# One transfer for both experts' weights, expert tokens gathered in three parts, buffers at multiples of 128 bytes

## The chip, the cores and the metric

The kernel runs on one core of a Trainium2 chip. The metric is the device time of one execution in microseconds (us); the median of three runs before the change is 3176.71 us.

## The reference

A sequence of 512 tokens with 1024 features passes through a first block of two layers (feed-forward, a mixer of three kinds of attention, feed-forward) and a second block (dilated attention beside a gated recurrence, then a mixture of experts). All is float32. The change touches the storage of all of them and the work of the last stage:

```python
def swiglu(x, wg, wu, wd):
    return (jax.nn.silu(x @ wg) * (x @ wu)) @ wd

def expert_choice_moe(h, w_router, w_gate, w_up, w_down):
    cap = max(1, CAPACITY_FACTOR * S // N_EXPERTS)          # 64 tokens for each of 16 experts
    aff = jax.nn.softmax(jnp.einsum('bsd,de->bse', h, w_router), axis=-1)
    gate, idx = lax.top_k(aff.transpose(0, 2, 1), cap)
    xin = jax.vmap(lambda hb, ib: hb[ib])(h, idx)
    hid = jax.nn.silu(jnp.einsum('becd,edf->becf', xin, w_gate)) * jnp.einsum('becd,edf->becf', xin, w_up)
    y = jnp.einsum('becf,efd->becd', hid, w_down) * gate[..., None]
    return jnp.zeros_like(h).at[bidx, idx].add(y)
```

## The kernel before

**Storage.** SBUF tensors lie one behind the other in the order of their allocation: x, h, h_lo, ring, mix, const, table, cols, rows, prob, share, probT, sq, rms, small, ones, mask16. All up to and with cols are whole multiples of 128 bytes long, or start at one; cols (360 words) and rows (416 words) have 3104 bytes together, 24 times 128 and 32. Many names are views into these tensors.

**Feed-forward.** Four times, 22 items each: an item is 128 hidden units, 1.5 MB of weights in one of the ring's four slots. Products are taken in parts: weights and inputs are split into a rounded high part and the rest, and each product is three matmuls over 512 tokens, low input by high weights, then two with the high input (L1588 to L1590). A layer's first feed-forward (ffn1) reads its input from `h_hi` and `h_lo`, the second (ffn2) from `x_parts_high`, at prob, and `x_parts_low`, in mix. The loops are otherwise the same; L1599 to L1601 are the products with the down weights. The two first items' first half is in L1350 to L1356.

**Projections.** L1394 (mixers of the first block) and L1553 (second block) run jobs of 24 matmuls, three for each of eight chunks of features; the high parts of their weights, `thirds_hi`, lie at prob. The output projection L1501 does the same with `out_hi`, which lies in mix. The second block's token products in L1553 take 256 columns.

**Experts.** The 16 experts are taken in pairs, and a pair in eight steps of 128 hidden units. A step needs for each expert 1 MB of gate and up weights and 0.5 MB of down weights. Four buffers of two times 1.5 MB are reloaded in turn. SyncE (SP) issues the loads in the order up(0), up(1), down(0), up(2), down(1), up(3), down(2), down(3), each for both experts, up when PE has finished the buffer's up products (`expert_up`), down when it has finished the down products (`y_ready`). The first contents of the buffers are loaded ahead, while the second block ends.

PE's order is written out: `experts_up` of the next step (L1859, first half), the transposition of this step's hidden values (L1889), the second half, then what the step has besides (the scatter of the last pair in step 0, spread and affinities in step 4, a gather chunk), then `experts_down` (L1870). The chosen tokens of an expert are gathered by matmuls with one-hot tiles `CHOICE` (L1809), which VectorE (DVE) makes (L2424). The tokens of the first eight experts, 512 columns, are gathered before the first step, chunk by chunk of features into eight PSUM banks; those of the other eight in eight chunks in the steps that `gathered` lists: four in pair 0, two each in pairs 1 and 2. ScalarE (ACT, L1308) and DVE (L2429) in turn bring each chunk into `XIN`. At the end DVE adds the scattered outputs to x, and x is stored.

## Time and profile before

| | us |
|---|---|
| median of three runs | 3176.71 (3176.26 to 3177.25) |
| the profiled execution's own time | 3176.03 |
| its span in the trace | 3174.2 |
| PE busy | 2973.4 (94%) |
| DVE, POOL, ACT busy | 1777.7, 1139.2, 914.8 |
| weights moved on SP's queue | 408.02 MB, 33.3% of 16 engines' span |

The span is one execution on the chip. A busy PE is not PE at its peak, since matmuls are pipelined and their ends are modelled; so the pace of a loop is read from the starts of the same instruction, not from durations. Idle time of an engine that isn't the bound costs nothing. The shares hold for the whole span, which has stages with different bounds.

### The profile page before, as it was taken

The numbers are of one execution on the slowest core, as the hardware profiler recorded it, in microseconds if no ns is written. First come the engines' busy times: TensorE is split into PE (matmuls) and PEld (weight loads), VectorE is DVE, ScalarE is ACT, GpSimd is POOL, SyncE is SP. The second block draws the span as 40 slices with busy tenths as digits, with TensorE's granted clock in tenths as the row PEclk, the third lists the DMA queues.
The fourth block names the chain that finished last, engine by engine and source line by source line (L and its number), as shares of the span: only waits on it lengthen the run. The fifth ranks groups of instructions, "written<-read, shape, count | busy, mean of one in ns | idle before, by whom it ended". The sixth has DMA issues, their size and how long they took to land.

```text
span 3174.2 us, 42627 instructions
## 1 busy us (share of the span) xinstructions
PE 2973.4 (94%) x16332; PEld 2247.8 (71%) x16332; DVE 1777.7 (56%) x2497; ACT 914.8 (29%) x1656; POOL 1139.2 (36%) x662
## 2 busy tenths in 40 slices
PE   6999999999999999999999999999998577999888
PEld 5888867667888878887676778887796466554444
DVE  6766654756666676667357666557536975111111
ACT  3222231543222232223225422223235651111111
POOL 4444344445444434442444544343443550000000
PEclk9999999999999999999999999999999788999999
DMA  5222222003222222222210132222230003999998
GB/s 188 92 99 99 80 80 80 1 21 120 100 94 85 100 94 88 96 99 80 99 41 2 46 119 96 99 99 77 100 120 1 20 1 159 390 417 417 417 417 353
DMA packets 58468, 411.46 MB, mean 130 GB/s; under 512 B 6480, under 2 KB 6736, under 8 KB 25424
## 3 DMA queue, kind: packets, MB, share of 16 engines
q1 hardware_dynamic: 58176, 408.02, 33.3%
q8 instruction: 103, 1.69, 0.2%
q0 software_dynamic: 144, 1.38, 0.1%
q14 instruction: 45, 0.37, 0.0%
HBM read 407.28 MB, written 2.10 MB: 129 GB/s over the span
## 4 chain that ended last, share of the span: by engine, by line
PE 77%; DVE 9%; DMA 7%; ACT 3%; issue 3%; SPq 1%; DVEq 0%; ACTq 0%
PE banks L1590 9%; PE banks L1589 9%; PE banks L1588 9%; PE banks L1394 6%; DMA experts<-moe_w 6%; PE banks L1553 5%; PE banks L1599 5%; PE banks L1600 5%; PE banks L1601 5%; PE banks L1859 4%; PE banks L1501 3%; PE banks L1637 3%; PE banks L1870 2%; PE banks L1665 2%; PE banks L1650 2%
## 5 line engine op out<-in xcount | busy, mean ns | idle before, releaser
L761 POOL TENSOR_TENSOR ffn_parts<-ring,ffn_parts 128x2048 fp32r<-128x2048 f32 x88 | 407.7, 4633 | 739.4 <-ACT ffn_parts L857 739.4
L2131 DVE SCALAR_TENSOR_TENSOR x<-banks,x 128x512 f32<-128x512 f32 x704 | 473.2, 690 | 302.6 <-PE banks L1601 302.2
L1859 PE MATMUL banks<-experts,mix 128*64 128x256 f32 x2048 | 256.3, 394 | 32.7 <-DMA experts<-moe_w 32.7
L1588 PE MATMUL banks<-x_parts_low,ffn_parts 128*128 128x512 f32 x672 | 264.5, 394 | 0.0
L1590 PE MATMUL banks<-x_parts_high,ffn_parts 128*128 128x512 f32 x672 | 264.4, 393 | 0.0
L1589 PE MATMUL banks<-x_parts_high,ffn_parts 128*128 128x512 f32 x672 | 264.3, 393 | 0.0
L1588 PE MATMUL banks<-h_lo,ffn_parts 128*128 128x512 f32 x672 | 262.4, 391 | 0.0
L1590 PE MATMUL banks<-h_hi,ffn_parts 128*128 128x512 f32 x672 | 261.6, 389 | 0.0
L1589 PE MATMUL banks<-h_hi,ffn_parts 128*128 128x512 f32 x672 | 261.6, 389 | 0.0
L857 ACT ACTIVATE ffn_parts<-ring 128x2048 fp32r<-128x2048 f32 x88 | 168.6, 1916 | 295.9 <-PE banks L1590 289.7
L766 POOL TENSOR_TENSOR ffn_parts<-ring,ffn_parts 128x1024 fp32r<-128x1024 f32 x88 | 212.7, 2417 | 104.6 <-ACT ffn_parts L861 104.6
L1859 PEld LDWEIGHTS banks<-experts,mix 128*64 128x64 f32 x2048 | 144.0, 141 | 140.7 <-DMA experts<-moe_w 49.1
L2455 DVE SCALAR_TENSOR_TENSOR late<-banks,late 128x128 f32<-128x128 f32 x64 | 22.3, 349 | 290.6 <-ACT late L1321 290.6
L930 ACT ACTIVATE mix<-mix 128x512 f32<-128x512 f32 x88 | 55.6, 632 | 444.7 <-DVE mix L2116 444.7
L861 ACT ACTIVATE ffn_parts<-ring 128x1024 fp32r<-128x1024 f32 x88 | 93.4, 1062 | 304.6 <-PE banks L1601 304.6
L983 ACT ACTIVATE probs<-banks,small 128x256 f32<-128x256 f32 (+4 forms) x256 | 120.5, 478 | 147.5 <-DVE small L2193 147.3
L1599 PE MATMUL banks<-ffn_parts 128*128 128x512 f32 x352 | 139.2, 395 | 8.9 <-issue 4.7
L1589 PEld LDWEIGHTS banks<-x_parts_high,ffn_parts 128*128 128x128 f32 x672 | 126.2, 188 | 29.6 <-issue 0.5
L1588 PEld LDWEIGHTS banks<-x_parts_low,ffn_parts 128*128 128x128 f32 x672 | 126.2, 188 | 29.5 <-issue 0.5
L1590 PEld LDWEIGHTS banks<-x_parts_high,ffn_parts 128*128 128x128 f32 x672 | 126.3, 188 | 28.5
L1599 PE MATMUL banks<-ffn_hidden,ffn_parts 128*128 128x512 f32 x352 | 138.5, 393 | 7.7 <-issue 4.4
L1588 PEld LDWEIGHTS banks<-h_lo,ffn_parts 128*128 128x128 f32 x672 | 126.2, 188 | 26.7 <-issue 0.5
(382 smaller groups left out, 6501.9 us busy)
## 6 DMA issues: line engine op xcount, KB each, us to landing
ring<-ffn_w SPq DMA_DIRECT2D x88, 1536.0 KB, 6.5
experts<-moe_w SPq DMA_DIRECT2D x128, 1024.0 KB, 19.2
experts<-moe_w SPq DMA_DIRECT2D x128, 512.0 KB, 18.2
ring<-mix_w SPq DMA_DIRECT2D x24, 1536.0 KB, 6.5
ring<-second_w SPq DMA_DIRECT2D x16, 1536.0 KB, 6.5
x<-x_in SPq DMA_DIRECT2D x8, 256.0 KB, 7.6
out<-x SPq DMA_DIRECT2D x8, 256.0 KB, 2.4
table<-const_in POOLq DMA_DIRECT2D x1, 1344.0 KB, 10.2
```

Source lines behind the costliest of these rows:

```text
L761: pool.tensor_tensor(s[:, 1], w, s[:, 0].bitcast(F32), ALU.subtract).then_inc(up_split, 1)
L766: pool.tensor_tensor(s[:, 1], w, s[:, 0].bitcast(F32), ALU.subtract).then_inc(down_split, 1)
L857: act.activation(W_UP[:, n % 2, 0], ring[:, (base + n) % SLOTS, 0:2048], ACT.Copy).then_inc(w_high, 1)
L1394: last = mm(bank[n % 4][0:j["rows"], 0:j["n"]], w, r, start=k == 0, stop=k == len(j["terms"]) - 1)
L1553: last = mm(o, w, r, start=k == 0, stop=k == len(j["terms"]) - 1)
L1588: mm(bank[n % 2 + 2 * a], w[:, 0, a, k], lo[:, k], start=k == 0, stop=False)
L1589: mm(bank[n % 2 + 2 * a], w[:, 0, a, k], hi[:, k], start=False, stop=False)
L1590: last = mm(bank[n % 2 + 2 * a], w[:, 1, a, k], hi[:, k], start=False, stop=k == KC - 1)
L1599: mm(bank[4 + q % 4], w[:, 0, P * q:P * q + P], g[:, 1], start=True, stop=False)
L1600: mm(bank[4 + q % 4], w[:, 0, P * q:P * q + P], g[:, 0], start=False, stop=False)
L1859: last = mm(o, XIN[:, k, P * p + 64 * e:P * p + 64 * e + 64], w[:, k], start=k == 0, stop=k == KC - 1, skip_group_check=True)
L2131: V.scalar_tensor_tensor(x[:, q], bank[4 + q % 4], scale, x[:, q], ALU.mult, ALU.add).then_inc(down_used, c.one(down_used))
```

## The change

Three edits in one.

*Addresses.* `rows` becomes 24 words longer, so that cols and rows together have 800 words, 25 times 128 bytes; prob and all that is allocated behind it move by 96 bytes. SPREAD moves from word 72 of cols to word 80.

*Transfers.* Three of the four buffers become contiguous pairs (two in the ring, one in mix), and the weights in memory are stored accordingly: for each step, each partition has the up weights of both experts side by side, then the down weights of both. One DMA brings both experts' up weights (2 MB), another both down weights (1 MB). The fourth buffer, in table and h, is still loaded in two each. `CHOICE` and the squares of the last norm move from mix to prob to make room.

*Gathers.* The columns are gathered in three parts: 0 to 255 before the first step, 256 to 511 in the eight steps of pair 0, 512 to 1023 in eight steps of pairs 1 to 3.

```diff
+SPREAD_AT = COL_DK + 1
...
-N_ROWS = ROW_OUT + H_DK + 32
+N_ROWS = ROW_OUT + H_DK + 56
...
-    CHOICE = [rounded(f"choice{i}", b, at, 1024) for i, (b, at) in enumerate((("mix", 11264), ("mix", 12288), ("mix", 13312), ("h", ITEM)))]
+    CHOICE = [rounded(f"choice{i}", b, at, 1024) for i, (b, at) in enumerate((("prob", 0), ("prob", 1024), ("prob", 2048), ("h", ITEM)))]
...
-    SQUARES3, SQ_SUM3 = [mix[:, 12288 + T * n:12800 + T * n] for n in range(3)], mix[:, 13824:14336]
+    last_squares = nc.alloc_sbuf_tensor_at("last_squares", [P, 4 * T], F32, offset=place["prob"]).ap().rearrange("p (b n) -> p b n", b=4)
+    SQUARES3, SQ_SUM3 = [last_squares[:, n] for n in range(3)], last_squares[:, 3]
...
-    MOE_AT = [("ring", (first_moe + s) % SLOTS * ITEM) for s in range(SLOTS)] + [("table", 0), ("prob", 0), ("h", 0), ("mix", 8192)]
-    MOE_SLOT = [nc.alloc_sbuf_tensor_at(f"experts{n}", [P, ITEM], F32, offset=place[b] + 4 * at).ap()
-                for n, (b, at) in enumerate(MOE_AT)]
+    assert first_moe % SLOTS == 0
+    MOE_PAIR = [nc.alloc_sbuf_tensor_at(f"experts{n}", [P, 2 * ITEM], F32, offset=place[b] + 4 * at).ap()
+                for n, (b, at) in enumerate((("ring", 0), ("ring", 2 * ITEM), ("mix", 8192)))]
+    MOE_APART = [nc.alloc_sbuf_tensor_at(f"expert_{b}", [P, ITEM], F32, offset=place[b]).ap() for b in ("table", "h")]
+    EXPERT_UP = [[t[:, 2048 * e:2048 * e + 2048] for e in range(2)] for t in MOE_PAIR] + [[t[:, 0:2048] for t in MOE_APART]]
+    EXPERT_DOWN = [[t[:, 4096 + 1024 * e:5120 + 1024 * e] for e in range(2)] for t in MOE_PAIR] + [[t[:, 2048:ITEM] for t in MOE_APART]]
+    EXPERT_LANDED = [16, 16, 16, 32]
...
-    assert place["rows"] == place["cols"] + 4 * N_COLS and COL_N2 + KC + T <= N_COLS + N_ROWS
-    SPREAD = rounded("spread", "cols", COL_N2 + KC, T)
-
-    gathered = lambda p, n: {(0, 1): 0, (0, 3): 1, (0, 5): 2, (0, 7): 3, (1, 3): 4, (1, 6): 5, (2, 3): 6, (2, 6): 7}.get((p, n))
+    assert place["rows"] == place["cols"] + 4 * N_COLS and SPREAD_AT + T <= N_COLS + N_ROWS
+    SPREAD = rounded("spread", "cols", SPREAD_AT, T)
+
+    GATHERS = [(0, 256), (256, 512), (512, 1024)]
+    LATER = {(0, n): (1, n) for n in range(KC)}
+    LATER.update({at: (2, q) for q, at in enumerate(((1, 2), (1, 5), (1, 7), (2, 2), (2, 5), (2, 7), (3, 2), (3, 5)))})
+    gathered = lambda p, n: LATER.get((p, n))
...
+        def up_loads(j, src):
+            if j < len(MOE_PAIR):
+                sp.dma_start(MOE_PAIR[j][:, 0:4096], src[:, 0:4096]).then_inc(up_in[j], 16)
+            else:
+                for e in range(2):
+                    sp.dma_start(EXPERT_UP[j][e], src[:, 2048 * e:2048 * e + 2048]).then_inc(up_in[j], 16)
...
+        for j in range(2):
             for r in (2 * j, 2 * j + 1):
...
+                sp.wait_ge(*released[base_moe + r - SLOTS])
+            up_loads(j, moe_w[j])
+            down_loads(j, moe_w[j])
+        sp.wait_ge(head_scaled, H_HEADS)
+        sp.dma_start(EXPERT_UP[3][0], moe_w[3][:, 0:2048]).then_inc(up_in[3], 16)
+        sp.dma_start(EXPERT_DOWN[3][0], moe_w[3][:, 4096:5120]).then_inc(down_in[3], 16)
+        sp.wait_ge(*released[-1])
+        up_loads(2, moe_w[2])
+        down_loads(2, moe_w[2])
+        sp.dma_start(EXPERT_UP[3][1], moe_w[3][:, 2048:4096]).then_inc(up_in[3], 16)
+        sp.dma_start(EXPERT_DOWN[3][1], moe_w[3][:, 5120:6144]).then_inc(down_in[3], 16)
...
                 sp.wait_ge(expert_up, i * STEPS + (j + 1 - STEPS))
-                loads(i, j, UP, up_in)
+                up_loads(j, weights_of(i, j))
...
-                    loads(i, j - 1, DOWN, down_in)
...
-            act.activation(XIN[:, q, 512 * s:512 * s + 512], bank[5 if s else q], ACT.Copy, scale=col(COL_N2 + q)).then_inc(gather_act, 1)
+            c0, c1 = GATHERS[s]
+            act.activation(XIN[:, q, c0:c1], bank[5 if s else q][:, 0:c1 - c0], ACT.Copy, scale=col(COL_N2 + q)).then_inc(gather_act, 1)
...
         def gather(q, i, s, o):
+            c0, c1 = GATHERS[s]
             for part, H in enumerate((HTOK_HI, HTOK_LO)):
-                last = mm(o, H[:, i, P * q:P * q + P], CHOICE[i][:, 512 * s:512 * s + 512], start=i + part == 0, stop=i + part == NT)
+                last = mm(o[:, 0:c1 - c0], H[:, i, P * q:P * q + P], CHOICE[i][:, c0:c1], start=i + part == 0, stop=i + part == NT)
...
-        def gather_chunk(q):
-            pe.wait_ge(choice_ready, 2 * NT)
-            if q:
-                pe.wait_ge((gather_act, gather_dve)[(q - 1) % 2], KC // 2 + (q - 1) // 2 + 1)
+        def gather_chunk(s, q):
+            pe.wait_ge(choice_ready, (s + 1) * NT)
+            before, q0 = (s, q - 1) if q else (s - 1, KC - 1)
+            pe.wait_ge((gather_act, gather_dve)[q0 % 2], KC // 2 * before + q0 // 2 + 1)
             for i in range(NT):
-                last = gather(q, i, 1, bank[5])
+                last = gather(q, i, s, bank[5])
             last.then_inc(gather_ready, 1)
...
-                pe.wait_ge(up_in[n % 4], c.next(up_in[n % 4], 32))
+                pe.wait_ge(up_in[n % 4], c.next(up_in[n % 4], EXPERT_LANDED[n % 4]))
...
-                    slot = (2 * n + e) % MOE_SLOTS
                     half = slice(64 * e, 64 * e + 64)
-                    w = MOE_SLOT[slot][:, 0:2048].rearrange("p (a k n) -> p k a n", a=2, k=KC)
+                    w = EXPERT_UP[n % 4][e].rearrange("p (a k n) -> p k a n", a=2, k=KC)
...
-                    w = MOE_SLOT[(2 * n + e) % MOE_SLOTS][:, 2048 + 512 * s:2560 + 512 * s]
+                    w = EXPERT_DOWN[n % 4][e][:, 512 * s:512 * s + 512]
...
-        iota = cst(C_IOTA, CAP).unsqueeze(1).to_broadcast([P, N_EXPERTS // 2, CAP])
-        for s in range(2):
+        for c0, c1 in GATHERS:
+            e0, e1 = c0 // CAP, c1 // CAP
+            iota = cst(C_IOTA, CAP).unsqueeze(1).to_broadcast([P, e1 - e0, CAP])
             for i in range(NT):
-                V.tensor_tensor(CHOICE[i][:, 512 * s:512 * s + 512].rearrange("p (e n) -> p e n", e=N_EXPERTS // 2),
-                                SLOT[:, i, 8 * s:8 * s + 8].unsqueeze(2).to_broadcast([P, N_EXPERTS // 2, CAP]), iota,
+                V.tensor_tensor(CHOICE[i][:, c0:c1].rearrange("p (e n) -> p e n", e=e1 - e0),
+                                SLOT[:, i, e0:e1].unsqueeze(2).to_broadcast([P, e1 - e0, CAP]), iota,
                                 ALU.is_equal).then_inc(choice_ready, 1)
...
-    moe_w = np.ascontiguousarray(moe_w.reshape(PAIRS_OF_EXPERTS, 2, MOE_ITEMS, P, ITEM).transpose(0, 2, 1, 3, 4)).reshape(-1, P, ITEM)
+    moe_w = moe_w.reshape(PAIRS_OF_EXPERTS, 2, MOE_ITEMS, P, ITEM).transpose(0, 2, 3, 1, 4)
+    moe_w = np.concatenate([moe_w[..., :2048].reshape(-1, P, 4096), moe_w[..., 2048:].reshape(-1, P, 2048)], axis=2)
```

SP's loop over the reloads, from its start, before; `experts_82` and `experts_83` are the two halves of the first buffer, ISA rows write the source's address:

```order
L660 ISA [waits expert_up]
L660 DMA experts_82<-moe_w 128x2048
L660 ISA
L660 DMA experts_83<-moe_w 128x2048
L674 REGISTER_ALU
L660 ISA [waits expert_up]
L660 DMA experts_84<-moe_w 128x2048
L660 ISA
L660 DMA experts_85<-moe_w 128x2048
L660 ISA [waits y_ready]
L660 DMA experts_82<-moe_w 128x1024
L660 ISA
```

The same place now, where `experts_83` is the whole first buffer:

```order
L664 ISA [waits expert_up]
L664 DMA experts_83<-moe_w 128x4096
L694 REGISTER_ALU
L664 ISA [waits expert_up]
L664 DMA experts_84<-moe_w 128x4096
L671 ISA [waits y_ready]
L671 DMA experts_83<-moe_w 128x2048
L694 REGISTER_ALU
```

Each pair of DMAs has become one of twice the width, under the same waits.

PE at the end of the first step of pair 0, before: the last matmul of the up products of step 1, the down products of step 0, then the up products of step 2:

```order
L1859 MATMUL banks<-experts_85,mix 64x256
L1870 MATMUL banks<-experts_82,hidden_turned 64x512 [waits down_in0,hid_copied]
L1870 MATMUL banks<-experts_83,hidden_turned 64x512
L1870 MATMUL banks<-experts_82,hidden_turned 64x512
L1870 MATMUL banks<-experts_83,hidden_turned 64x512
L1859 MATMUL banks<-experts_86,mix 64x256 [waits up_in2]
```

And now, where `experts_84` is the second buffer:

```order
L1880 MATMUL banks<-experts_84,mix 64x256 x8
L1831 MATMUL banks<-choice_64,h_lo 128x256 [waits gather_dve,choice_ready]
L1831 MATMUL banks<-choice_64,tokens_lo 128x256
L1831 MATMUL banks<-choice_65,h_lo 128x256
L1831 MATMUL banks<-choice_65,tokens_lo 128x256
L1831 MATMUL banks<-choice_66,h_lo 128x256
L1831 MATMUL banks<-choice_66,tokens_lo 128x256
L1831 MATMUL banks<-choice_67,h_lo 128x256
L1831 MATMUL banks<-choice_67,tokens_lo 128x256
L1891 MATMUL banks<-experts_83,hidden_turned 64x512 [waits down_in0,hid_copied]
L1891 MATMUL banks<-experts_83,hidden_turned 64x512 x3
L1880 MATMUL banks<-experts_85,mix 64x256 [waits up_in2]
```

A chunk of eight matmuls over 256 columns has come between the up products of step 1 and the down products of step 0; before, this step had none and every other step of pair 0 had one over 512 columns.

## Rows read from the trace of the kernel before

**Rows 1.** The page: span, then PE and GB/s in 40 equal slices.
```profile
span 3174.2 us, 42627 instructions
...
PE   6999999999999999999999999999998577999888
...
GB/s 188 92 99 99 80 80 80 1 21 120 100 94 85 100 94 88 96 99 80 99 41 2 46 119 96 99 99 77 100 120 1 20 1 159 390 417 417 417 417 353
```

**Rows 2.** The page: the chain that ended last, shares by line.
```profile
PE banks L1590 9%; PE banks L1589 9%; PE banks L1588 9%; PE banks L1394 6%; DMA experts<-moe_w 6%; PE banks L1553 5%; PE banks L1599 5%; PE banks L1600 5%; PE banks L1601 5%; PE banks L1859 4%; PE banks L1501 3%; PE banks L1637 3%; PE banks L1870 2%; PE banks L1665 2%; PE banks L1650 2%
```

**Rows 3.** L1588 by source: ns, first and last start; first ffn1, then ffn2.
```profile
L1588 PE MATMUL banks<-h_lo,ffn_parts x288: 389/389/390, 1165.8 to 1453.4; 128*128 128x512 f32 x144
...
L1588 PE MATMUL banks<-x_parts_low,ffn_parts x288: 389/393/393, 1881.7 to 2173.7; 128*128 128x512 f32 x144
```

**Rows 4.** Timeline of PE (start, duration): L1394, then L1501, layer 0.
```profile
409.75 0.40 PE L1394 MATMUL banks<-h_lo,thirds_hi 128*128 128x512 f32 x1
...
414.62 0.40 PE L1394 MATMUL banks<-h_lo,thirds_hi 128*128 128x512 f32 x1
...
708.65 0.39 PE L1501 MATMUL banks<-h_lo,out_hi 128*128 128x512 f32 x1
...
711.41 0.39 PE L1501 MATMUL banks<-h_lo,out_hi 128*128 128x512 f32 x1
...
712.54 0.39 PE L1501 MATMUL banks<-h_hi,out_hi 128*128 128x512 f32 x1
...
740.42 0.39 PE L1501 MATMUL banks<-h_hi,out_hi 128*128 128x512 f32 x1
```

**Rows 5.** Timeline of all engines, from the first choice to the first reload.
```profile
2679.05 4.91 DVE L2424 TENSOR_TENSOR choice<-small,const 128x512 fp32r<-128x512 f32 x8
...
2679.89 0.77 PE L1809 MATMUL banks<-choice,h_lo 128*128 128x512 f32 x1 [1.13 <-DVE choice L2424]
...
2696.07 1.30 PE L1859 MATMUL banks<-experts,mix 128*64 128x256 f32 x10
...
2701.07 0.88 SPq L660 DMA_DIRECT2D experts<-moe_w  x2
```

**Rows 6.** L1553 by source, the form with 256 columns.
```profile
L1553 PE MATMUL banks<-ring_lo,h_hi x192: 279/283/387, 2325.3 to 2393.6; 128*128 128x256 f32 x192
```

**Rows 7.** Windows: length, busy us by engine, granted clock, DMA share, GB/s.
```profile
2680.00:2700.00 20.00, 20.00 (x99) 15.56 (x99) 6.96 (x11) 2.76 (x4) 0.00 (x0) 0.92 0.00 1
2700.00:2710.00 10.00, 9.46 (x75) 5.36 (x76) 1.18 (x5) 2.57 (x5) 0.00 (x0) 1.00 0.79 288
2800.00:2880.00 80.00, 79.79 (x526) 42.70 (x526) 17.95 (x36) 10.96 (x29) 0.00 (x0) 1.00 1.02 417
2960.00:3040.00 80.00, 70.70 (x483) 36.52 (x479) 10.81 (x27) 9.33 (x26) 0.00 (x0) 0.98 1.02 417
```

**Rows 8.** L1889 by source, one a step: early steps, then late ones.
```profile
L1889 PE MATMUL banks<-const,late x27: 327/329/332, 2703.1 to 2884.9; 128*128 128x128 f32 x27
...
L1889 PE MATMUL banks<-const,late x28: 327/329/477, 2955.1 to 3157.2; 128*128 128x128 f32 x28
```

**Rows 9.** Waits from 2880 us on: total, times, longest.
```profile
PE banks L1859 <- DMA experts<-moe_w: 32.5, 14, 5.0
```

**Rows 10.** Windows: two with 4 KB rows alone in flight, two with 8 KB.
```profile
2760.10:2762.80 2.70, 2.70 (x12) 1.65 (x10) 1.85 (x4) 0.37 (x1) 0.00 (x0) 1.00 1.03 410
2820.80:2823.20 2.40, 2.40 (x20) 1.26 (x18) 0.56 (x2) 0.00 (x0) 0.00 (x0) 1.00 1.03 410
2917.20:2923.20 6.00, 2.66 (x16) 0.95 (x14) 0.35 (x1) 0.37 (x1) 0.00 (x0) 0.90 1.02 423
2948.00:2953.40 5.40, 3.37 (x24) 1.48 (x22) 0.35 (x1) 0.37 (x1) 0.00 (x0) 1.00 1.01 422
```

**Rows 11.** Windows inside a lone ring load, rows of 12 KB.
```profile
1350.40:1354.20 3.80, 3.80 (x19) 3.14 (x18) 1.38 (x2) 0.63 (x1) 0.00 (x0) 1.00 0.81 330
2101.96:2105.90 3.94, 3.94 (x19) 3.20 (x18) 1.39 (x2) 0.63 (x1) 0.00 (x0) 1.00 0.93 356
```

More of the change, by code:

```diff
@@ L650, in _ @@
             load(base_second + r, second_w[r])
-        UP, DOWN, STEPS = slice(0, 2048), slice(2048, ITEM), MOE_SLOTS // 2
-        def first_loads(j, part, landed):
-            for r in (2 * j, 2 * j + 1):
-                sp.dma_start(MOE_SLOT[r][:, part], moe_w[r][:, part]).then_inc(landed[j], 16)
-        def loads(i, j, part, landed):
-            for r in (2 * j, 2 * j + 1):
-                src = moe_w[bass.ds(i * MOE_SLOTS + r, 1)].rearrange("a p n -> (a p) n")
-                sp.dma_start(MOE_SLOT[r][:, part], src[:, part]).then_inc(landed[j], 16)
@@ L662, in _ @@
-        for j in range(STEPS):
-            if j < SLOTS // 2:
-                for r in (2 * j, 2 * j + 1):
-                    sp.wait_ge(*released[base_moe + r - SLOTS])
-            elif j == SLOTS // 2:
-                sp.wait_ge(head_scaled, H_HEADS)
-            else:
-                sp.wait_ge(*released[-1])
-            first_loads(j, UP, up_in)
-            first_loads(j, DOWN, down_in)
+        STEPS = MOE_SLOTS // 2
+        def up_loads(j, src):
[4 more added lines that the diff above has]
+                    sp.dma_start(EXPERT_UP[j][e], src[:, 2048 * e:2048 * e + 2048]).then_inc(up_in[j], 16)
@@ new lines, in down_loads, with weights_of @@
+        def down_loads(j, src):
+            if j < len(MOE_PAIR):
+                sp.dma_start(MOE_PAIR[j][:, 4096:6144], src[:, 4096:6144]).then_inc(down_in[j], 16)
+            else:
+                for e in range(2):
+                    sp.dma_start(EXPERT_DOWN[j][e], src[:, 4096 + 1024 * e:5120 + 1024 * e]).then_inc(down_in[j], 16)
+        def weights_of(i, j):
+            return moe_w[bass.ds(i * STEPS + j, 1)].rearrange("a p n -> (a p) n")
+        for j in range(2):
+            for r in (2 * j, 2 * j + 1):
+                sp.wait_ge(*released[base_moe + r - SLOTS])
+            up_loads(j, moe_w[j])
+            down_loads(j, moe_w[j])
@@ L674, in _ @@
                 sp.wait_ge(expert_up, i * STEPS + (j + 1 - STEPS))
-                loads(i, j, UP, up_in)
+                up_loads(j, weights_of(i, j))
                 if j:
                     sp.wait_ge(y_ready, i * STEPS + (j - STEPS))
-                    loads(i, j - 1, DOWN, down_in)
+                    down_loads(j - 1, weights_of(i, j - 1))
             sp.wait_ge(y_ready, i * STEPS)
-            loads(i, STEPS - 1, DOWN, down_in)
+            down_loads(STEPS - 1, weights_of(i, STEPS - 1))
         for q in range(KC):
@@ L1328, in _ @@
                     act.activation(SPREAD, bank[7], ACT.Copy).then_inc(spread_copied, 1)
-                q = gathered(p, n)
-                if q is not None and q % 2 == 0:
-                    gathered_even(1, q)
+                later = gathered(p, n)
+                if later is not None and later[1] % 2 == 0:
+                    gathered_even(*later)
         pair_outputs(PAIRS_OF_EXPERTS - 1)
@@ L1833, in scatter @@
             copied = [q for (a, n), q in [((a, n), gathered(a, n)) for a in range(p + 1) for n in range(EXPERT_STEPS)] if q is not None]
-            pe.wait_ge(gather_act, KC // 2 + len([q for q in copied if q % 2 == 0]))
-            pe.wait_ge(gather_dve, KC // 2 + len([q for q in copied if q % 2]))
+            pe.wait_ge(gather_act, KC // 2 + len([q for _, q in copied if q % 2 == 0]))
+            pe.wait_ge(gather_dve, KC // 2 + len([q for _, q in copied if q % 2]))
             for q in range(KC):
@@ L1900, in _ @@
                 if gathered(p, n) is not None:
-                    gather_chunk(gathered(p, n))
+                    gather_chunk(*gathered(p, n))
                 experts_down(n)
@@ L2461, in _ @@
                     moe_affinities(p + 1)
-                q = gathered(p, n)
-                if q is not None and q % 2:
-                    gathered_odd(1, q)
+                later = gathered(p, n)
+                if later is not None and later[1] % 2:
+                    gathered_odd(*later)
         moe_outputs(PAIRS_OF_EXPERTS - 1)
```

5 lines of the change are left out of this document (3 added, 2 removed).

## The prediction

> **What bounds the kernel now.** I read the page first: the busy shares in 40 slices and the chain that ended last. Up to slice 33, TensorE (PE) is busy nine tenths or more in nearly every slice while the DMA moves some 100 GB/s; from slice 35 on the rate stands at 417 GB/s and PE falls back to eight tenths [rows 1]. The chain agrees: the lines with the large shares are matmuls of the two feed-forward blocks (L1588 to L1601) and of the projections (L1394, L1553), and one transfer, the experts' weights, has 6% [rows 2]. So there are two kernels in one: a long part that runs at PE's pace, and an expert stage that runs at the pace of the DMA. The three edits of the change must be priced in different parts.
>
> In the expert stage the windows show DMA share 1.02 and 417 GB/s both where PE is busy all the time and where it is busy 88% [rows 7]. PE's waits for expert weights all fall behind 2880 us, 32.5 us in total [rows 9]. Before that PE works off the lead of four full buffers: the transposition of each step (L1889, one a step) comes every (2884.9 - 2703.1) / 26 = 6.99 us early on, and every (3157.2 - 2955.1) / 27 = 7.49 us later [rows 8]. The later figure is the DMA's pace, 3.146 MB a step. Hence the end of the kernel is set by when the stream of reloads starts, 2701.07 us [rows 5], and by how long 60 steps of weights take. PE's 94% for the whole span says nothing about this stage.
>
> **Part 1, addresses.** Everything allocated behind `rows` (prob, share, probT, sq, rms, small, ones, mask16) starts 32 bytes past a multiple of 128, since cols and rows together have 776 words; 24 more words make 800, and all of it starts at multiples of 128. Who reads it on the path? ffn2 reads its normed input `x_parts_high` from prob, where ffn1 reads `h_hi` from h. The two loops are otherwise alike, and both keep PE full. The same 288 matmuls of L1588, with all that lies between, take 1453.4 - 1165.8 = 287.6 us in ffn1 and 2173.7 - 1881.7 = 292.0 us in ffn2 [rows 3]. That is 4.4 us in 18 items of a layer's 22, 0.24 us an item; over 44 items of ffn2, 10.7 us. I take 10.3 (the first item of a layer is partly set by its start).
>
> The projections have their weights' high parts (`thirds_hi`) in prob. In L1394 seven triplets of matmuls take 414.62 - 409.75 = 4.87 us, 232 ns a matmul; L1501, whose weights lie in mix, at a multiple of 128, takes (740.42 - 712.54) / 123 = 227 ns in a long run, but behind a pause (711.41 - 708.65) / 12 = 230 ns [rows 4]. The quick pace thus comes only after a dozen matmuls without a break, and the projections run in jobs of 24 with a break between most. There are 256 + 144 + 48 triplets that read `thirds_hi` (L1394, L1553, L1350 to L1356). At 15 ns a triplet that is 6.7 us at most; I take 2.5, for half of each job at the old pace and some of the rest lost to breaks, with 0 and 6 as bounds. Part 1: 12.8 us, between 0 (the address was not the reason) and 16.7.
>
> **Part 2, the first gather.** The loads of all four buffers have landed by 2680, and the DMA stands still from there to 2700, 0.00 of its time [rows 7]. What it waits for is PE: the first gather, 64 matmuls over 512 columns, from 2679.89 to 2696.07, then the first expert product, which frees the first buffer [rows 5]. The change gathers 256 columns there. The granted clock is 0.92 on average over 2680 to 2700 [rows 7]: some 3.2 us at the lower level of 1.2 GHz behind an idle PE, then 2.4 GHz. A matmul of this kind over 256 columns takes (2393.6 - 2325.3) / 191 / 3 = 0.119 us at the upper level [rows 6], 0.24 at half the clock: 13 in the first 3.2 us, and 51 x 0.119 = 6.1 us. So 9.3 us instead of 16.2. The first choice tile is also half as wide, and VectorE writes eight of 512 in 4.91 us [rows 5], so PE starts some 0.3 earlier: 7.2 us, between 6 and 8. The evictions of the gathered columns are halved too and stay behind PE. The last choice tiles now come behind eight small ones, done some 5.3 us after 2679.05, before VectorE is wanted for its first eviction.
>
> The columns 256 to 511 move into the first pair of experts, one chunk a step, and those from 512 on into pairs 1 to 3. The loop gets 64 x 0.119 = 7.6 us more PE work and, as an allowance of mine, 3 us for eight more switches between gather and expert products. It is spread over four pairs: 10.6 / 32 = 0.33 us a step, 6.99 becomes 7.32 us, still under the DMA's pace of 7.4 (below). That is what hides it: PE is ahead by the buffers, and the 32.5 us it waits later [rows 9] shrink. If that cover failed the price would be the excess over the DMA's pace. At the very start, where the buffers were just filled, the last DMA of the first round waits for the fourth step's down product, about 0.4 us longer than the queue lasts: I count 0.4 against the change.
>
> **Part 3, larger transfers.** In three of four steps both experts' weights come in one DMA with rows of 16 and 8 KB, instead of two with rows of 8 and 4 KB. Bytes and buffers are the same; SP issues fewer DMAs, but it isn't late now. The price is in the rows' own rate. In stretches where only 4 KB rows are in flight the DMA moves 410 GB/s, where only 8 KB rows are, 422 to 423 [rows 10]. Over 16 engines that is 160 ns a row of 4 KB and 310 ns a row of 8 KB: 150 ns for 4 KB and about 9 ns for being a row. A row of 16 KB should take 9 + 4 x 150 = 611 ns. A step has 16 rows of each size on an engine, 16 x (310 + 160) = 7.52 us, as [rows 8] shows; with pairs, 8 x (611 + 310) = 7.37. That saves 0.15 us in 45 of the 60 reloaded steps, 6.8 us. Bounds: no row of 16 KB is in this trace. 9 us if also half the completions go; 0 if long rows are cut in the queue; and below nothing by the lone ring loads with rows of 12 KB, which move 330 / 0.81 = 407 and 356 / 0.93 = 383 GB/s while busy [rows 11]. Those loads are alone and pay for their start and end, so I go by the saturated rows. Nobody can hide this term: the DMA is the bound.
>
> The first loads change order (mix, then the second half of the fourth buffer, both behind the last projection job), but all of them land by 2680, before PE asks. The squares of the last norm move to prob at the same cost. SPREAD moves to a multiple of 64; the scatter that reads it lies in the DMA-bound stage, except the last one, where VectorE's additions are slower. All of this I cost at nothing.
>
> **Sum.** 10.3 + 2.5 + 7.2 - 0.4 + 6.8 = 26.4 us. The profiled execution took 3176.0 us (span 3174.2), so 3149.6; the median of the runs is 0.7 higher: 3150 us.
>
> Two pages of the Trainium skill speak against terms of this sum. "Advanced Engine Details and Errata", section Memory Cachelines, has SBUF in lines of 16 bytes; a start 32 bytes off covers the same number of lines, so by it part 1 would bring nothing. The 287.6 against 292.0 us [rows 3] don't agree with it, unless the place and not the address makes the difference. "DMA: Bandwidth & Descriptors", section Why small descriptors are slow, gives a fixed cost of about 3 cycles a packet, an estimate of 3.5 ns at that page's 850 MHz; by it part 3 would be 16 x 3.5 x 45 ns = 2.5 us and the time 3154. The 9 ns worked out above are against it.
>
> **Rivals.**
> - *The address is not the reason.* All slow operands lie in one corner of SBUF as well as off the multiple of 128; if the corner or the neighbours' traffic slows them, part 1 is 0: 3163 us. For: no tensor of that corner is read by a long run of matmuls at a good address. Also, runs of 256 columns with the operand in prob are not slower. Against: the quick pace is the same 227 ns for h and mix, two different places.
> - *Long rows are cut or gain nothing*: part 3 is 0, 3157 us. For: no row of 16 KB was seen. Against: the step from 4 to 8 KB.
> - *The gathers in the loop become the bound.* If a step of pairs 0 to 3 takes 7.6 us instead of 7.32, PE starves the DMA by 0.2 us in 32 steps and part 2 is given back: 3157. Against: 32.5 us of waits to spend.
> - *Slower than before: long rows run like the lone ring loads.* At 383 GB/s a paired step takes 8.21 us, 0.69 more, x 45 = 31 us, less the 19.6 of the other parts: 3188. It decides from 395 GB/s down. Against: 8 KB rows in a full queue already run at 422.
>
> **How the numbers follow.** The sum as it stands: 65 in 100, with its own range of 3144 to 3156. The address is not the reason: 13. Rows gain nothing: 11. Gathers bind: 5. Slower: 3. More than the sum (all of the 6.7 us of projections, and smaller reads of prob and sq in the attention): 3. The range reaches to the two cases at 3157 and leaves out 3163 and 3188 and what lies below: 3142 to 3159. A measurement of this kernel can tell about 0.2%, 6 us, from no change. All cases but one gain more: faster 0.94, the same 0.03 (two cases at once), slower 0.03.
>
> **What the profile of the changed kernel would show.** Part 1: 288 matmuls of L1588's successor in ffn2 take the 287.6 us of ffn1; if still 292, the address was not the reason. Part 2: the gather ends some 9 us after it starts, the first reload is issued about 4.6 us behind that, and the DMA share stays above 1.0 from there on; a dip in pairs 0 to 3 shows PE as the bound. Part 3: 425 to 430 GB/s in stretches of paired transfers, some 450 us from the first reload's issue to the last transposition instead of 456 [rows 5, 8]. A rate under 395 would turn the result. The sum is wrong if a part of the projections' gain turns up in waits of ScalarE or VectorE, which I didn't follow job by job.

## The result

The changed kernel takes 3161.43 us (median of 5, 3161.38 to 3165.75); the kernel before, run beside it, 3177.25. The ratio is 0.9952 with a 95% interval of 0.994 to 0.9963: faster by 15.8 us, or 0.5%. The forecast was 3150, 26.7 us below the median of 3176.71 that it started from, with a range of 3142 to 3159. The direction held, the size did not: two fifths of the gain are missing. The profiled execution of the changed kernel took 3165.75 us, 4.3 above its median; 2.9 us of that lie in the attention of the second layer, between the projections and ffn2, a stretch that takes between 208.4 and 211.7 us in the traces here, and 211.5 and 208.7 in two executions of this same kernel; so times below are compared stretch by stretch.

The page of the changed kernel, span, PE and GB/s in 40 slices, answers to [rows 1]:

```profile
span 3164.0 us, 42500 instructions
...
PE   6999999999999999999999999999998567999988
...
GB/s 182 99 99 99 80 78 82 2 5 136 95 86 98 100 82 98 99 99 64 95 62 2 41 120 100 90 89 97 80 120 21 21 1 160 378 423 423 423 423 349
```

The four full slices of the expert stage run at 423 GB/s instead of 417. In the long part ahead of it PE's digits are the same but for one, and nothing can be read from them: there one has to ask for single lines.

L1609, the low input by the high weights, for the same 288 matmuls as in [rows 3] (ns of one, first and last start), first ffn1, then ffn2:

```profile
L1609 PE MATMUL banks<-h_lo,ffn_parts x288: 389/389/389, 1164.7 to 1452.4; 128*128 128x512 f32 x144
...
L1609 PE MATMUL banks<-x_parts_low,ffn_parts x288: 388/388/393, 1884.4 to 2174.3; 128*128 128x512 f32 x144
```

ffn1 takes 1452.4 - 1164.7 = 287.7 us as before. ffn2 takes 2174.3 - 1884.4 = 289.9: 292.0 has become neither 287.6 nor stayed, but lies halfway. An item takes 16.45 us now; it was 16.56, and in ffn1 it is 16.32.

The projections of the second block, L1553 before and L1574 now, the form with `thirds_hi`, before:

```profile
L1553 PE MATMUL banks<-h_lo,thirds_hi x144: 392/392/801, 2215.4 to 2323.5; 128*128 128x512 f32 x144
```

and in the changed kernel:

```profile
L1574 PE MATMUL banks<-h_lo,thirds_hi x144: 392/393/794, 2215.8 to 2324.5; 128*128 128x512 f32 x144
```

2323.5 - 2215.4 = 108.1 us before, 108.7 now. The projections have not become quicker at all; here they are slower by 0.6 us.

The start of the expert stage in the changed kernel, a timeline (start, duration): the first choices, the first gather, the first expert product, the first reload, as in [rows 5]:

```profile
2679.56 5.18 DVE L2446 TENSOR_TENSOR choice<-small,const 128x256 fp32r<-128x256 f32 x12
...
2680.13 0.55 PE L1831 MATMUL banks<-choice,h_lo 128*128 128x256 f32 x1 [0.87 <-DVE choice L2446]
...
2689.70 0.44 PE L1880 MATMUL banks<-experts,mix 128*64 128x256 f32 x2
...
2694.69 0.34 SPq L664 DMA_DIRECT2D experts<-moe_w  x1
```

From the first gather to the first expert product 9.6 us pass; it was 2696.07 - 2679.89 = 16.2 [rows 5]. The reload follows 5.0 us behind, as it did.

Windows of the changed kernel (length, busy us of the engines, granted clock, DMA share, GB/s), answering to [rows 7]:

```profile
2680.00:2700.00 20.00, 19.34 (x145) 15.91 (x145) 7.48 (x19) 3.82 (x7) 0.00 (x0) 0.89 0.22 78
2700.00:2710.00 10.00, 10.00 (x73) 5.35 (x73) 1.09 (x3) 1.38 (x4) 0.00 (x0) 1.00 0.99 396
2800.00:2880.00 80.00, 80.00 (x523) 43.12 (x521) 17.76 (x36) 10.90 (x28) 0.00 (x0) 1.00 1.01 423
2960.00:3040.00 80.00, 67.96 (x445) 34.72 (x445) 10.09 (x23) 8.40 (x24) 0.00 (x0) 0.94 1.01 424
```

The DMA share stays at 1.01, with a small dip right behind the start (396 GB/s in 2700 to 2710), and no dip after that in the pairs where the gathers were added. PE's waits for expert weights from 2880 us on (total, times, longest) have shrunk from 32.5 us [rows 9] to

```profile
PE banks L1880 <- DMA experts<-moe_w: 15.7, 6, 4.1
```

All 64 transpositions, one a step (ns, first and last start), before:

```profile
L1889 PE MATMUL banks<-const,late x64: 327/329/477, 2703.1 to 3161.1; 128*128 128x128 f32 x64
```

and now:

```profile
L1910 PE MATMUL banks<-const,late x64: 327/329/476, 2696.8 to 3150.4; 128*128 128x128 f32 x64
```

From the first to the last, 3161.1 - 2703.1 = 458.0 us have become 3150.4 - 2696.8 = 453.6. Between kernels with the same transfers into the same buffer addresses this stretch varies by 1.7 us (451.9 to 453.6 in six traces with paired transfers).

| where | predicted, us | found in the two traces, us |
|---|---|---|
| ffn2, 44 items | -10.3 | 44 x (16.56 - 16.45) = -4.8 |
| projections | -2.5 (0 to -6) | +1.2 (0.0 and +0.1 in the layers, +1.1 in the second block with its token products) |
| first gather | -7.2 | -6.6 |
| steps of the expert stage | -6.8 + 0.4 | -4.4 |
| between the last token product and the first gather | 0 | -1.3 |
| sum | -26.4 | -15.9, beside -15.8 measured |

So the missing ten us are nearly all in part 1, the addresses.

### The profile page after: what moved, and what is told of

The parts are those of the page before. It is cut to its first block, busy times and chain, and to the rows that moved or that the text cites. A ratio compares the mean times of both kernels' runs of the same rounds, so it can differ in the third digit from the quotient of the medians.

```text
span 3164.0 us, 42500 instructions
## 1 busy us (share of the span) xinstructions
PE 2973.6 (94%) x16396; PEld 2253.4 (71%) x16396; DVE 1780.5 (56%) x2505; ACT 914.9 (29%) x1660; POOL 1138.3 (36%) x662
## 4 chain that ended last, share of the span: by engine, by line
PE 81%; DVE 8%; DMA 5%; ACT 3%; issue 3%; SPq 0%; DVEq 0%; ACTq 0%
PE banks L1611 10%; PE banks L1610 10%; PE banks L1609 10%; PE banks L1415 7%; PE banks L1880 5%; PE banks L1574 5%; PE banks L1620 5%; PE banks L1621 5%; PE banks L1622 5%; DMA experts<-moe_w 3%; PE banks L1522 3%; PE banks L1658 3%; PE banks L1891 3%; PE banks L1686 2%; PE banks L1671 2%
## 5 line engine op out<-in xcount | busy, mean ns | idle before, releaser
L1609 PE MATMUL banks<-h_lo,ffn_parts 128*128 128x512 f32 x672 | 262.2, 390 | 0.0
L1609 PE MATMUL banks<-x_parts_low,ffn_parts 128*128 128x512 f32 x672 | 261.8, 390 | 0.0
L1880 PE MATMUL banks<-experts,mix 128*64 128x256 f32 x1536 | 191.4, 393 | 15.7 <-DMA experts<-moe_w 15.7
L1880 PEld LDWEIGHTS banks<-experts,mix 128*64 128x64 f32 x1536 | 107.9, 140 | 94.9 <-issue 25.2
L1609 PEld LDWEIGHTS banks<-x_parts_low,ffn_parts 128*128 128x128 f32 x672 | 126.1, 188 | 28.1 <-issue 0.5
L1610 PEld LDWEIGHTS banks<-h_hi,ffn_parts 128*128 128x128 f32 x672 | 126.1, 188 | 26.6 <-issue 0.5
```

The costliest lines, as they stand in the source:

```text
L1609: mm(bank[n % 2 + 2 * a], w[:, 0, a, k], lo[:, k], start=k == 0, stop=False)
L1610: mm(bank[n % 2 + 2 * a], w[:, 0, a, k], hi[:, k], start=False, stop=False)
L1880: last = mm(o, XIN[:, k, P * p + 64 * e:P * p + 64 * e + 64], w[:, k], start=k == 0, stop=k == KC - 1, skip_group_check=True)
```

## Experiments

Two theories were open on part 1. The changed kernel's program puts x, h, h_lo, ring and mix, the operands that the quick loops read, at addresses that are 128 past a multiple of 256 (x starts at 16512). prob, which was 160 past one before the change, now starts at a multiple of 256 exactly. **Phase:** what counts is not a round address but that the operands of a loop agree with one another modulo 256 or more. **Place:** what is left of the cost belongs to where prob lies in SBUF.

### 32 words more behind rows

```diff
-N_ROWS = ROW_OUT + H_DK + 56
+N_ROWS = ROW_OUT + H_DK + 88
```

> The changed kernel with 32 more words behind rows, so that prob and all behind it start at 128 past a multiple of 256 (and of 1024), as h, h_lo, ring and mix do; in the changed kernel prob starts at a multiple of 256. Nothing else is changed. Theory A (phase): the matmuls keep their quick pace only if all their operands start at the same address modulo some power of two above 128. Then an item of ffn2 takes 16.32 us instead of 16.45, 44 x 0.13 = 5.7 us less, and the projections' triplets come down from 700 ns towards 681, up to 448 x 0.019 = 8.5 us less: 3161.4 - 5.7 - (0 to 8.5) = 3147 to 3156. Theory B (place): what is left of the cost in ffn2 comes from the place of prob in SBUF. Then an item of ffn2 stays at 16.45 us, the triplets at 700 ns, and the time at 3161.

Measured: 3150.98 us, ratio to before 0.9919 (0.9905 to 0.9932). ffn2 and the second block's projections of this kernel, by source:

```profile
L1609 PE MATMUL banks<-x_parts_low,ffn_parts x288: 389/389/389, 1872.7 to 2160.3; 128*128 128x512 f32 x144
...
L1574 PE MATMUL banks<-h_lo,thirds_hi x144: 387/389/799, 2203.0 to 2309.3; 128*128 128x512 f32 x144
```

ffn2 takes 2160.3 - 1872.7 = 287.6 us, the time of ffn1 to the tenth. The projections take 106.3 us, 2.4 less than in the changed kernel. 128 bytes more, at the same end of SBUF, bring what the prediction had counted for part 1. Place falls as the explanation, phase stands.

### 96 words more

```diff
-N_ROWS = ROW_OUT + H_DK + 56
+N_ROWS = ROW_OUT + H_DK + 152
```

> The changed kernel with 96 more words behind rows: prob starts at 128 past a multiple of 256, but at 384 past a multiple of 512, where h, h_lo, ring and mix start at 128 past one. Theory A with a modulus of 256: as in the run with 32 words, 16.32 us for an item of ffn2, 3147 to 3156. Theory A with a modulus of 512 or more: ffn2 stays near 16.45 us and the time at 3159 to 3162. Theory B (place): 16.45 us and 3161 too; the run with 32 words tells these two apart.

Measured: 3147.62 us, 0.9905 (0.989 to 0.992), not to be told apart from the run with 32 words.

```profile
L1609 PE MATMUL banks<-x_parts_low,ffn_parts x288: 389/389/389, 1879.2 to 2166.8; 128*128 128x512 f32 x144
...
L1574 PE MATMUL banks<-h_lo,thirds_hi x144: 387/389/799, 2209.6 to 2315.9; 128*128 128x512 f32 x144
```

287.6 and 106.3 us again: it is enough to agree modulo 256; 384 against 128 modulo 512 costs nothing.

### h moved instead of prob

```diff
+    sb("pad_h", 32)
     h = sb("h", KC * T).rearrange("p (k t) -> p k t", k=KC)
+    sb("pad_behind_h", 32)
...
-N_ROWS = ROW_OUT + H_DK + 56
+N_ROWS = ROW_OUT + H_DK + 88
```

> The kernel of the run with 32 more words (all matmul operands at 128 past a multiple of 256), with 32 words of padding ahead of h and 32 behind it: h, in a far corner of SBUF from prob, starts at a multiple of 256, all else stays at 128 past one. Theory A (phase modulo 256, wherever the tensor lies): ffn1, which reads h_hi beside h_lo and weights in mix, takes 16.45 us an item instead of 16.32, 44 x 0.13 = 5.7 us more; ffn2 stays at 16.32; the projections, which read h too, go from 228 ns a matmul back to about 233, up to 8 us more; 3151 + 6 to 14 = 3157 to 3165. Theory B (the place of prob, not the address): nothing changes, 16.32 us for both and 3151.

Measured: 3152.72 us, 0.9921 (0.9906 to 0.9936). By source, ffn1, ffn2, and the projections:

```profile
L1611 PE MATMUL banks<-h_lo,ffn_parts x288: 388/388/393, 1160.3 to 1450.1; 128*128 128x512 f32 x144
...
L1611 PE MATMUL banks<-x_parts_low,ffn_parts x288: 389/389/389, 1878.8 to 2166.5; 128*128 128x512 f32 x144
...
L1576 PE MATMUL banks<-h_lo,thirds_hi x144: 388/388/793, 2207.8 to 2314.7; 128*128 128x512 f32 x144
```

Now ffn1 takes 1450.1 - 1160.3 = 289.8 us and ffn2 287.7: the cost has gone to the loop that reads the odd tensor, in another corner of SBUF. That is what phase said and place excluded. The total was expected 4 us higher, though. The projections rose only to 106.9 us, not 108.7: not every mixture of phases costs alike. And the expert stage got shorter:

```profile
L1912 PE MATMUL banks<-const,late x64: 327/328/476, 2687.3 to 3138.1; 128*128 128x128 f32 x64
```

3138.1 - 2687.3 = 450.8 us instead of 453.4 in the run with 32 words, 1.1 below the shortest of the six traces named above. No theory had said that; h is one of the buffers that the weights are loaded into, and the next run follows it.

### All but prob moved

```diff
+    sb("first_pad", 32)
     x = sb("x", KC * T).rearrange("p (k t) -> p k t", k=KC)
```

> The changed kernel with 32 words of padding ahead of x, the first tensor: prob starts at 128 past a multiple of 256, and h, h_lo, ring and mix at a multiple of 256, the reverse of the changed kernel. Theory A1 (what counts is that the operands agree with one another modulo 256): ffn1 16.32 us an item, ffn2 16.45, the projections at 233 ns, 3161 as the changed kernel. Theory A2 (128 past a multiple of 256 is itself the good address): now h, h_lo and mix are all at the bad one, so ffn1 is slowed too, to 16.45 or more, and the time goes to 3167 or above.

Measured: 3158.62 us, 0.994 (0.9925 to 0.9955). By source, ffn1 and ffn2:

```profile
L1610 PE MATMUL banks<-h_lo,ffn_parts x288: 389/389/389, 1164.3 to 1451.9; 128*128 128x512 f32 x144
...
L1610 PE MATMUL banks<-x_parts_low,ffn_parts x288: 388/388/393, 1884.9 to 2174.8; 128*128 128x512 f32 x144
```

287.6 and 289.9 us, as in the changed kernel. The addresses are the reverse of it, the times the same: it is agreement that counts, and neither 0 nor 128 past a multiple of 256 is better for the matmuls. The total is 2.8 us below the changed kernel's, which the intervals don't separate; but in the trace the expert stage is shorter; a window of it and the transpositions:

```profile
2800.00:2880.00 80.00, 80.00 (x521) 43.06 (x519) 17.88 (x36) 10.89 (x28) 0.00 (x0) 1.00 1.01 428
```

```profile
L1911 PE MATMUL banks<-const,late x64: 327/328/476, 2696.9 to 3145.3; 128*128 128x128 f32 x64
```

428 GB/s where the changed kernel had 423, and 3145.3 - 2696.9 = 448.4 us instead of 453.6, with the same DMAs and rows. The only thing that differs for them is that all buffers of weights start 128 bytes further, at multiples of 256.

### 64 past a multiple of 256

```diff
-N_ROWS = ROW_OUT + H_DK + 56
+N_ROWS = ROW_OUT + H_DK + 72
```

> The changed kernel with 16 more words behind rows: prob starts at 64 past a multiple of 256, 64 off from h, h_lo, ring and mix; before it was 32 off, in the changed kernel 128 off. Theory A1: any difference modulo 256 costs; between 16.45 us for an item of ffn2 (128 off) and 16.56 (32 off), and 3161 to 3167. If the cost were one of alignment to 64 bytes alone, as a step, the item would be 16.45 and the time 3161; if it grows as the difference shrinks below 128, nearer to 16.5.

Measured: 3167.88 us, 0.9971 (0.9961 to 0.998).

```profile
L1609 PE MATMUL banks<-x_parts_low,ffn_parts x288: 388/398/400, 1883.9 to 2178.2; 128*128 128x512 f32 x144
...
L1574 PE MATMUL banks<-h_lo,thirds_hi x144: 388/394/793, 2221.4 to 2328.4; 128*128 128x512 f32 x144
```

2178.2 - 1883.9 = 294.3 us in ffn2, 16.69 an item: outside what was expected, and dearer than both 32 off (292.0) and 128 off (289.9). In the projections it is the other way round: 2328.4 - 2221.4 = 107.0 us, against 108.1 (32 off) and 108.7 (128 off). So the cost is no simple function of the offset, and for one loop half measures can be worse than none.

### The addresses alone, as the change has them

```diff
-N_ROWS = ROW_OUT + H_DK + 32
+N_ROWS = ROW_OUT + H_DK + 56
...
-    SPREAD = rounded("spread", "cols", COL_N2 + KC, T)
+    SPREAD = rounded("spread", "cols", SPREAD_AT, T)
```

> The kernel before with the first edit alone: rows 24 words longer and SPREAD at word 80; transfers and gathers as before. If the terms add, as the two traces say: ffn2 -2.16 us in each of two layers, the projections 0, the expert stage as before, so 4.3 us less than before, 3172 to 3173. By the prediction's own term it would be 12.8 less, 3164. If the alignment also helps the experts' stage, a gap from the first reload to the last transposition shorter than 460 us would show it.

Measured: 3172.39 us, 0.999 (0.9981 to 0.9999).

```profile
L1589 PE MATMUL banks<-x_parts_low,ffn_parts x288: 388/388/392, 1875.7 to 2165.6; 128*128 128x512 f32 x144
```

289.9 us in ffn2, as in the changed kernel. Alone, the first edit brings 4.6 us by the medians (0.3 to 6.0 by the interval), where the prediction had 12.8. The expectation had named one more sign, a shorter expert stage, and it is there:

```profile
2800.00:2880.00 80.00, 79.48 (x532) 42.37 (x533) 17.28 (x36) 11.34 (x30) 0.00 (x0) 1.00 1.02 419
```

```profile
L1890 PE MATMUL banks<-const,late x64: 327/328/477, 2695.2 to 3151.6; 128*128 128x128 f32 x64
```

419 GB/s instead of 417, and 3151.6 - 2695.2 = 456.4 us instead of 458.0, with the transfers of the kernel before. In that kernel prob is the start of one of the eight buffers of weights, and here it starts at a multiple of 256.

### The addresses alone, agreeing modulo 256

```diff
-N_ROWS = ROW_OUT + H_DK + 32
+N_ROWS = ROW_OUT + H_DK + 88
...
-    SPREAD = rounded("spread", "cols", COL_N2 + KC, T)
+    SPREAD = rounded("spread", "cols", SPREAD_AT, T)
```

> The kernel before with addresses changed alone, prob and all behind it at 128 past a multiple of 256 like the other operands; transfers and gathers as before. The prediction's part 1 was 12.8 us. If the operands' agreement is its whole cause: 2 x 4.8 us in ffn2 and 3 to 6 in the projections and second block, 3177 - (12.6 to 15.6) = 3161 to 3164. If the change's other edits were needed for it, less than 10: above 3167.

Measured: 3164.79 us, 0.9967 (0.9955 to 0.9979).

```profile
L1589 PE MATMUL banks<-x_parts_low,ffn_parts x288: 389/389/389, 1870.7 to 2158.3; 128*128 128x512 f32 x144
...
L1554 PE MATMUL banks<-h_lo,thirds_hi x144: 387/389/799, 2201.0 to 2307.3; 128*128 128x512 f32 x144
```

2158.3 - 1870.7 = 287.6 and 106.3 us. The medians differ by 11.6 us, a little less than the 12.6 expected at least, which lies within the interval of the measurement (6.7 to 14.3). So the prediction's 12.8 was about the price of the disagreement, but the change did not remove the disagreement.

### The pairs split again

```diff
-                sp.dma_start(MOE_PAIR[j][:, 0:4096], src[:, 0:4096]).then_inc(up_in[j], 16)
+                for e in range(2):
+                    sp.dma_start(MOE_PAIR[j][:, 2048 * e:2048 * e + 2048], src[:, 2048 * e:2048 * e + 2048]).then_inc(up_in[j], 16)
...
-    EXPERT_LANDED = [16, 16, 16, 32]
+    EXPERT_LANDED = [32, 32, 32, 32]
```

and the same for the down weights.

> The changed kernel with the paired transfers split: each expert's up and down weights of the three paired buffers come in a DMA of their own, to the same places, rows of 8 and 4 KB as before the change. Addresses and gathers stay as changed. Theory: the saving of the third edit is in the rows' rate, 457 - 452 us from the first to the last packet plus 0.4 at the start, 5.3 us, which goes back: 3166 to 3167, and 417 GB/s instead of 423. Rival: the rate came from the addresses or the order in the queue, not from the rows; then 423 GB/s stays, and 3161.

Measured: 3169.56 us, 0.9973 (0.9962 to 0.9984). A window and the transpositions:

```profile
2800.00:2880.00 80.00, 80.00 (x525) 43.13 (x521) 17.90 (x36) 11.27 (x29) 0.00 (x0) 1.00 1.02 416
```

```profile
L1913 PE MATMUL banks<-const,late x64: 327/328/476, 2695.4 to 3154.7; 128*128 128x128 f32 x64
```

416 GB/s, and 3154.7 - 2695.4 = 459.3 us, 5.7 more than the changed kernel: the whole saving of the third edit (4.4 in the two traces above), and it is in the rows. Each engine has 45 x 16 = 720 rows more to move, 5.7 us / 720 = 7.9 ns a row, uncertain by some 2 ns, an estimate from the 1.7 us by which this stretch varies. The total rose by 8.1 us, more than the 5.3 expected; the interval (3165 to 3172 against the 3177 before) reaches down to what was expected.

### The gather in two parts again

```diff
-    GATHERS = [(0, 256), (256, 512), (512, 1024)]
-    LATER = {(0, n): (1, n) for n in range(KC)}
-    LATER.update({at: (2, q) for q, at in enumerate(((1, 2), (1, 5), (1, 7), (2, 2), (2, 5), (2, 7), (3, 2), (3, 5)))})
+    GATHERS = [(0, 512), (512, 1024)]
+    LATER = {at: (1, q) for q, at in enumerate(((0, 1), (0, 3), (0, 5), (0, 7), (1, 3), (1, 6), (2, 3), (2, 6)))}
```

> The changed kernel with the second edit undone: columns gathered in two parts of 512, the first ahead of the first step, the second in the eight steps of the kernel before. Addresses and transfers stay as changed. Theory: the start of the stream of reloads moves by what the trace of the changed kernel shows for the first gather, 15.9 - 9.4 = 6.5 us, and the 0.4 us lost at the start of the stream comes back: 3161.4 + 6.5 - 0.4 = 3167.5, with the first reload some 20 us behind the start of the gather instead of 14. Rival: the later gathers in pairs 0 to 3 cost the DMA's stream as much as the early start brings; then 3161 to 3163, with more than 2 us less between the first reload and the last transposition.

Measured: 3167.59 us, 0.9968 (0.9959 to 0.9977). The timeline of the start:

```profile
2681.35 0.76 PE L1830 MATMUL banks<-choice,h_lo 128*128 128x512 f32 x1 [1.14 <-DVE choice L2445]
...
2699.00 0.44 PE L1879 MATMUL banks<-experts,mix 128*64 128x256 f32 x2
...
2703.99 0.34 SPq L663 DMA_DIRECT2D experts<-moe_w  x1
```

2699.00 - 2681.35 = 17.7 us from the first gather to the first expert product, against 9.6 in the changed kernel, the reload 5.0 behind; the stretch varies by a microsecond or so between executions (16.2 in the kernel before). The medians differ by 6.2 us, though the intervals touch (0.9959 to 0.9977 here, 0.994 to 0.9963 there): the second edit is worth about what the start of the stream moved. From the first to the last transposition it takes 452.9 us, within the spread of the kernels with three parts, so the gathers that went into the loop cost nothing that can be seen.

### The changed kernel again, and all tensors at multiples of 256

> The changed kernel once more, beside the others on one chip: 3161 to 3163, an item of ffn2 at 16.45 us and 422 GB/s.

Measured: 3161.18 us, 0.995 (0.9937 to 0.9964), as the first time.

```diff
+    sb("first_pad", 32)
     x = sb("x", KC * T).rearrange("p (k t) -> p k t", k=KC)
...
-N_ROWS = ROW_OUT + H_DK + 56
+N_ROWS = ROW_OUT + H_DK + 88
```

> The changed kernel with 32 words of padding ahead of x and 32 more words behind rows: x, h, h_lo, ring, mix, table and prob all start at multiples of 256. Theory: two effects add. All operands agree modulo 256, so ffn2 takes 16.32 us an item and the projections keep 228 ns, as with 32 words behind rows alone, 3151; and the rows of the experts' weights land at multiples of 256, which in the run with padding ahead of x alone made each row 3 to 4 ns shorter and the stream 427 GB/s instead of 422, 3.8 us in 150 MB, 4.8 in all: 3146. Rival: the rate of that run belongs to the chip or the run, not to the address: 422 GB/s and 3151.

Measured: 3146.82 us, 0.9903 (0.9887 to 0.9918), 14.4 us below the changed kernel on the same chip. ffn2, a window, and the transpositions; and for comparison the transpositions of the run with 32 words:

```profile
L1610 PE MATMUL banks<-x_parts_low,ffn_parts x288: 389/389/389, 1882.9 to 2170.5; 128*128 128x512 f32 x144
```

```profile
2800.00:2880.00 80.00, 80.00 (x521) 43.06 (x521) 17.94 (x36) 11.28 (x29) 0.00 (x0) 1.00 1.01 428
```

```profile
L1911 PE MATMUL banks<-const,late x64: 327/328/477, 2691.5 to 3139.8; 128*128 128x128 f32 x64
```

```profile
L1910 PE MATMUL banks<-const,late x64: 327/328/476, 2682.5 to 3135.9; 128*128 128x128 f32 x64
```

287.6 us in ffn2, and 3139.8 - 2691.5 = 448.3 us in the expert stage against 3135.9 - 2682.5 = 453.4. Both effects are there and add in the trace. By total time it can't be told from the runs with 32 and 96 words, whose intervals overlap with its own; all three beat both kernels.

## Why the prediction was wrong

**What bounds the kernel** held. The long part runs at PE's pace and the expert stage at the DMA's; each edit showed in the stage where it was put, and nothing was hidden or given back.

**Part 1, addresses,** is the step that failed: 12.8 us predicted, about 4 found. The premise was that "24 more words make 800, and all of it starts at multiples of 128", and that this makes prob as good an operand as h. It rested on one comparison, a loop with prob at 32 past a multiple of 128 against one with h at a multiple of 128, and took the difference for a matter of 128. What the good operands share was not looked at further: all of them start at 128 past a multiple of 256. The runs show that agreement modulo 256 is what counts: with prob 0, 128, 64 and 32 bytes off from the others (modulo 256) the 288 matmuls in ffn2 take 287.6, 289.9, 294.3 and 292.0 us; moving h instead brings the cost to ffn1, and moving everything but prob leaves it in ffn2. The trace of the changed kernel also says which matmuls pay. In ffn2 the 48 up products of an item, two of three of which read prob, start 225.9, 228.3 and 232.5 ns behind one another in nearly every triplet (226.5 to 227.0 with 32 words more); the 24 down products, none of which reads prob, are back at 226.6 to 226.8 ns from the sixth on. The change brought prob from 32 off to 128 off, which is half the way for ffn2 and a step back for the projections. For these the term was 2.5 us less; the change made them 1.2 us longer, and with agreeing addresses the second block's alone take 108.1 - 106.3 = 1.8 us less. Measured term by term, part 1 brought 4.8 - 1.2 = 3.6 us.

The prediction cited a page of the Trainium skill against this term, "Advanced Engine Details and Errata", section Memory Cachelines, by whose lines of 16 bytes an offset of 32 should cost nothing. The four times above don't agree with that: all four offsets are multiples of 16.

**The rival** on part 1 was all or nothing: "the address is not the reason", 3163 us, at 13 in 100. The result lies at 3161, near to its time, and that rival is false: with agreeing addresses ffn2 takes the time of ffn1, so the address is the whole reason of their difference. That the time came so near to this rival's is chance. A rival in which the address is right and the new one is not yet good was missing, and its price could have been had from the spread between 0 and 12.8. The range, drawn to reach the cases at 3157 and no further, ended at 3159.

**Part 2, the first gather,** held: 6.6 us from the first gather on, with 0.3 more from the smaller first choice tile (the gather starts 0.57 us behind it, not 0.84), and 6.2 us in the run that undoes the edit, where 7.2 was predicted. The cover that was named, PE's lead, was there: no dip of the DMA share in pairs 0 to 3 beyond the first steps.

**Part 3, larger transfers,** held in its mechanism and came out smaller: 5.7 us by the run that splits the pairs, 4.4 between the two traces, where 6.8 was predicted. The price of a row, worked out as 9 ns from rows of 4 and 8 KB, is 7.9 over all reloads. A row of 16 KB moves in one piece and takes 614 ns at the median, where 611 was worked out. The allowance of 0.4 us at the start, for the first queue, is not shown: the stream is below its rate there (396 GB/s in the first window), but so it is in the kernel before (374 GB/s from 2706 to 2711). One reading of the prediction was off: it took 3157.2 for the last transposition, which is the last but one; the last starts at 3161.1, so the 456 us from the first reload to it are 460.0, and they have become 3150.4 - 2694.7 = 455.7. The Trainium skill's fixed cost of about 3 cycles a packet ("DMA: Bandwidth & Descriptors", section Why small descriptors are slow), an estimate of 3.5 ns, would give 720 x 3.5 = 2.5 us; both the 5.7 and the 4.4 measured are more than that. The rivals of long rows at 383 GB/s, and of rows that gain nothing, are both excluded by 423 against 416 GB/s.

**Not in the sum** was most of the 1.3 us between the last token product and the first gather, the stage of dilated attention and recurrence (0.3 of it is the choice tile). The run with the addresses alone has 1.2 us of it, so it probably belongs to the first edit; which instruction gains there was not followed.

## What to carry to other kernels

When a loop of matmuls is slower than its twin, list the start addresses of all operands modulo several powers of two, and look for what the operands of the quick loop have in common with each other, not for a round number. Here agreement modulo 256 bytes was worth 10 us to the changed kernel, and it took 128 bytes of padding. A term that rests on one good and one bad address needs a rival in which the new address is a third kind.

## What the runs showed of the hardware

The cost of operands that don't agree modulo 256 is a few ns a matmul of 128x512 (16.32 us against 16.45, 16.56 or 16.69 for an item of 72 matmuls, 1.8 to 5.1 ns each on average), it went with the address and not with the place in SBUF, and it doesn't grow or fall evenly with the offset. Only the offsets named here were tried. Whether what must agree is the two operands of one matmul, those of matmuls behind one another, or also what other engines access meanwhile was not taken apart, and so the reason in the hardware stays open.

The DMA's stream of weights gained from the address it writes to: with all buffers at multiples of 256 it moved 428 GB/s instead of 423 with the same rows, 5 us in the expert stage, in two kernels out of two. Two runs with an eighth of the buffers at a multiple of 256 gained in part: 1.6 us with prob there (the addresses alone) and 2.6 us with h there. The second is not clean: ring, mix and table moved by 256 bytes too (ring and mix from 128 to 384 past a multiple of 512), and rows of 16 KB, which go to ring and mix alone, took 612 ns instead of 614 at the median (611 with all buffers at multiples of 256). That the multiple of 256 is the reason, and not another property of these addresses, was not taken apart further.
